# First output group of a pool layer in plain fp32, split in two, with the order of its attention steps and of weight conversions beside the norms changed

### Which function is being tuned?

```python
def pool_layer(x, mem, mem_norm, norm_mix, w_in, w_group, scale, w_mem_kv, w_out, norm_ffn, w_gu, w_down):
    b, s, _ = x.shape
    proj = rmsnorm(x, norm_mix) @ w_in
    u_pool, q_mem = proj[..., :POOL_WIDTH], proj[..., POOL_WIDTH:]      # 768 and 256 wide
    pooled = multiscale_pool(u_pool).reshape(b, s, N_POOL_GROUPS, POOL_GROUP)
    grouped = jnp.einsum("bsgc,gcd->bsgd", pooled, w_group).reshape(b, s, POOL_WIDTH) * scale
    mk, mv = memory_kv(mem, mem_norm, w_mem_kv)
    mem_out = memory_attention(q_mem, mk, mv)                           # 4 heads
    x = x + jnp.concatenate([grouped, mem_out], axis=-1) @ w_out
    return x + swiglu(rmsnorm(x, norm_ffn), w_gu, w_down)
```

### What was edited?

`outa` group 0 is no longer split: its weights and `mixa` are multiplied in plain fp32, chunks 2 to 5 in a step of its own ("early") behind `wg` 0, chunks 0, 1, 6 and 7 in the group. The attention steps come from the general `ticks`, in which each head's B stands in its own step, and not two heads' together. The conversions that stood apart (`oh`, `ol`) are gone, and the conversion of `outa` 1 goes where the general rule places it, with `wg` 1. Beside the norms a conversion is no longer cut in two pieces around the last squares: both halves follow them. At the last pair of the SSM norm the conversion goes ahead of the square, and so does the load of the table for exponential and logarithm.

```diff
@@ -244,7 +244,7 @@
-THREE = [("outa", i) for i in range(4)]
+THREE = [("outa", i) for i in range(1, 4)]
 FOLDED = ("x1", "mem", "mixa", "ffna", "ffnb")
 BRANCHES = ("fox", "mla")
 SOFTMAX = ("fox", "mla", "mema", "memb")
@@ -378,25 +378,9 @@
     st += late("mixa", down("1"))
     st += [("g", "qma", 0), ("ns", "mixa", 3), ("nm", "mixa"), ("g", "pool", 2)]
-    pool = [[("g", "pool", 1)], [("g", "pool", 0), ("pl", 0), ("g", "memkv", 2)], [("g", "wg", 2)], [("g", "wg", 1)],
-            [("g", "wg", 0), ("mh", 2), ("mh", 1), ("oh", "outa", 0)],
-            [("mh", 0), ("ol", "outa", 0), ("mh", 3), ("oh", "outa", 1), ("ol", "outa", 1), ("g", "memkv", 3)]]
-
-    def pooled_layer(heads):
-
-
-        n = len(heads)
-        out = []
-        for t in range(n + 2):
-            out += starts(heads, t)
-            out += [("D", *heads[t - 2])] if t >= 2 and heads[t - 2][1] % 2 else []
-            out += [("C", *heads[t - 1])] if 1 <= t <= n else []
-            if t < n:
-                out += [("B", *h) for h in heads[t:t + 2] if t % 2 == 0] + [("P", *heads[t])]
-            out += pool[t]
-        return out
-
-    st += pooled_layer([("mema", h) for h in range(4)])
+    pool = [[("g", "pool", 1)], [("g", "pool", 0), ("pl", 0), ("g", "memkv", 2)], [("g", "wg", 2)], [("g", "wg", 1), ("mh", 2)],
+            [("g", "wg", 0), ("early",), ("mh", 1)], [("mh", 0), ("g", "memkv", 3), ("mh", 3)]]
+    st += ticks([("mema", h) for h in range(4)], lambda t: pool[t])
     st += late("ffna", [("g", "outa", n) for n in range(4)]) + [("nm", "ffna"), ("ffn", "a")]
     mixb = late("mixb", down("a"))
     for i in range(4):
@@ -534,9 +518,6 @@
 HALVES = {k: n for n, k in enumerate(k for k in LOAD if k[0][:4] == "down" and k[1] % 2 == 0)}
-APART = {s[1:] for s in STEPS if s[0] == "oh"}
-
-
 def split_before():
@@ -545,8 +526,6 @@
     at = {}
     for n, key in BY_SPLIT.items():
-        if key in APART:
-            continue
         g = LAST[BY_SPLIT[n - 2]] if n >= 2 else -1
         before = BY_LOAD.get(LOAD[key] - RING)
         if before is not None and before not in SPLITS:
@@ -1102,6 +1081,25 @@
                               ring[:, u % RING, k * 256 + m * P:k * 256 + (m + 1) * P], mix_sb[:, k, :],
                               start=(m, k) == (0, 0), stop=k == KC - 1, skip_group_check=True)
                 return last
+
+            def first_out(ks):
+
+                g, u = GROUP["outa", 0], LOAD["outa", 0]
+                for m in range(2):
+                    for k in ks:
+                        last = mm(banks[g % RING][:, m * S:m * S + S],
+                                  ring[:, u % RING, k * 256 + m * P:k * 256 + (m + 1) * P], mixa[:, k, :],
+                                  start=(m, k) == (0, 2), stop=k == KC - 1, skip_group_check=True)
+                return last
+
+            def early():
+
+                g, u = GROUP["outa", 0], LOAD["outa", 0]
+                pe.wait_ge(landed[u % RING], 16 * (u // RING + 1))
+                pe.wait_ge(evacuated[g % RING], g // RING)
+                have("wg", 2)
+                have("wg", 1)
+                first_out(range(2, 6))
             def group(stage, i, half=None):
                 g = GROUP[stage, i]
@@ -1202,8 +1200,13 @@
                         last = product(banks[g % RING][:, m * S:m * S + S],
                                        [(W[:, o + j * P:o + (j + 1) * P], pooled[:, r, :]) for j, r in enumerate(NEAR[q])])
                 elif stage == "outa":
-                    pe.wait_ge(mixa_lo, 4)
-                    last = feature3(stage, i, 256, two3, None, (mixa_h, mixa_l))
+                    if i == 0:
+                        have("wg", 0)
+                        pe.wait_ge(headed, O_USE["mema", 1] + 1)
+                        last = first_out((0, 1, 6, 7))
+                    else:
+                        pe.wait_ge(mixa_lo, 4)
+                        last = feature3(stage, i, 256, two3, None, (mixa_h, mixa_l))
                 elif stage == "kk":
                     last = feature3(stage, i, 256, two3, after("mixb") if i == 0 else None, (xn2h, xn2l), half)
                 elif stage == "kv":
@@ -1443,6 +1446,8 @@
                     group(*s[1:], half=0)
                 elif s[0] == "ahead":
                     ahead(*s[1:])
+                elif s[0] == "early":
+                    early()
                 elif s[0] == "ffn":
                     ffn(s[1])
                 elif s[0] == "ns":
@@ -1521,12 +1526,12 @@
                 act.wait_ge(grouped, g + 1)
                 return banks[g % RING], evacuated[g % RING]
-            def high(raw, q, wait_landed, wait_used=None, pieces=(0, 1)):
+            def high(raw, q, wait_landed, wait_used=None):
                 act.wait_ge(*wait_landed)
                 if wait_used is not None:
                     act.wait_ge(*wait_used)
-                for a, e in (halves_of(raw.shape[-1])[m] for m in pieces):
+                for a, e in halves_of(raw.shape[-1]):
                     A(w_hi[:, q % 2, a:e], raw[:, a:e], ACT.Copy).then_inc(hi_ready, 1)
             def head_high(i):
@@ -1535,19 +1540,13 @@
                 a, e = i * SLOT // 4, (i + 1) * SLOT // 4
                 A(w_hi[:, 0, a:e], ring[:, 0, a:e], ACT.Copy).then_inc(hi_ready if i % 2 else head_hi, 1)
-            def splits(g, behind=None, pieces=(0, 1)):
+            def splits(g, behind=None):
                 for key in split_at(g, behind):
                     u, q = LOAD[key], SPLITS[key]
                     if q == 0:
                         continue
                     high(ring[:, u % RING, 0:w[key[0]].shape[-1]], q, (landed[u % RING], 16 * (u // RING + 1)),
-                         used(BY_SPLIT[q - 2]) if q >= 2 else None, pieces)
-
-            def behind(name, piece):
-
-                for g, norm in LAST_PAIR.items():
-                    if norm == name:
-                        splits(g, behind=True, pieces=(piece,))
+                         used(BY_SPLIT[q - 2]) if q >= 2 else None)
             def group(stage, i):
                 if (stage, i) == ("brs", 3):
@@ -1660,10 +1659,8 @@
             def squares(name, i=None):
                 ch, p, _, _ = NORMS[name]
                 src, _, _ = norm_io(name)
-                if i == 0 and name in ("mixa", "mixb", "last") :
+                if i == 0 and name in ("mixa", "mixb", "last") or (name, i) == ("ssm", 3):
                     exp_and_ln()
-                if i == 3:
-                    behind(name, 0)
                 for wait in input_ready(name, i) if (name, i) != ("last", 3) else ():
                     act.wait_ge(*wait)
                 if name in LATE and name not in ("x1", "ssm"):
@@ -1705,7 +1702,9 @@
                     last.then_inc(gained, 1)
                 if i == 3:
                     n["wide"] += 1
-                    behind(name, 1)
+                    for g, norm in LAST_PAIR.items():
+                        if norm == name:
+                            splits(g, behind=True)
             def norm_rstd(s):
@@ -1886,10 +1885,6 @@
                         act.wait_ge(evacuated[g % RING], g // RING + 1)
                     A(flat(mixa_h[:, 2 * s[1]:2 * s[1] + 2, :]), flat(mixa[:, 2 * s[1]:2 * s[1] + 2, :]), ACT.Copy)\
                         .then_inc(mixa_hi, 1)
-                elif s[0] == "oh":
-                    u, q = LOAD[s[1:]], SPLITS[s[1:]]
-                    high(ring[:, u % RING, 0:w[s[1]].shape[-1]], q, (landed[u % RING], 16 * (u // RING + 1)),
-                         used(BY_SPLIT[q - 2]))
                 elif s[0] == "rest":
                     act.wait_ge(rest_in, 32)
                     A(expA[:, :], par[:, par_at["A_log"]:par_at["A_log"] + 2 * SSM_H], ACT.Exp, bias=C("zero"))\
@@ -1915,11 +1910,10 @@
                     ffn(s[1])
                 elif s[0] == "hi":
                     high_parts(*s[1:], -1)
+                    if s[1:] == ("ssm", 3):
+                        splits(GROUP["gate", 11])
                 elif s[0] == "sq":
                     squares(*s[1:])
-                    if s[1:] == ("ssm", 3):
-                        splits(GROUP["gate", 11])
-                        exp_and_ln()
                 elif s[0] == "nm":
                     norm_rstd(s)
                 elif s[0] == "xt":
@@ -1974,16 +1968,14 @@
                 g = GROUP[stage, i]
                 dve.wait_ge(evacuated[g % RING], g // RING + 1)
-            def low(raw, q, it, count, pieces=(0, 1)):
-
-                for m in pieces:
-                    a, e = halves_of(raw.shape[-1])[m]
+            def low(raw, q, it, count):
+
+                for m, (a, e) in enumerate(halves_of(raw.shape[-1])):
                     dve.wait_ge(hi_ready, it * 2 * RING + (2 * count - 1 + m))
                     last = V.tensor_tensor(w_lo[:, q % 2, a:e], raw[:, a:e], w_hi[:, q % 2, a:e], ALU.subtract)
                     if m == 0 and count == 2:
                         last.then_inc(head_low, 1)
```

(22 more changed lines are left out.)

### What does the profiler show before the change?

How to read it: one execution, slowest core, us unless ns; L and a number is a source line. 1 busy time by engine, 2 the same in 40 slices (tenths; PEclk the granted TensorE clock), 3 DMA queues, 4 the chain that set the end, 5 groups by cost and what they waited for, 6 DMA issues and landing times.

```text
span 1089.8 us, 19490 instructions
## 1 busy us (share of the span) xinstructions
PE 1075.3 (99%) x7460; PEld 980.7 (90%) x7460; DVE 818.7 (75%) x1334; ACT 633.5 (58%) x1048; POOL 98.9 (9%) x112
## 2 busy tenths in 40 slices
PE   8999999999999999999999999999999999999997
PEld 8987999999999999988989888888999888888886
DVE  6855898678787999976775888877756447888754
ACT  6666766555746666555534655546667655555453
POOL 0000211046200333300000000000000000000000
PEclk9999999999999999999999999999999999999999
DMA  9445533556455555556626455455743136554551
GB/s 344 150 150 198 198 137 122 180 172 206 156 203 179 194 185 179 205 167 213 223 78 231 159 193 190 168 161 189 247 162 117 39 129 229 189 190 166 162 194 56
DMA packets 33900, 190.99 MB, mean 175 GB/s; under 512 B 3916, under 2 KB 7268, under 8 KB 16676
## 3 DMA queue, kind: packets, MB, share of 16 engines
q1 hardware_dynamic: 33252, 188.95, 49.5%
q10 hardware_dynamic: 576, 1.05, 0.3%
HBM read 187.86 MB, written 2.12 MB: 174 GB/s over the span
## 4 chain that ended last, share of the span: by engine, by line
PE 82%; DVE 10%; issue 4%; ACT 2%; DMA 1%; DVEq 1%; SPq 0%; ACTq 0%
PE bank L1007 31%; PE bank L1018 17%; PE bank L1019 9%; PE bank L1067 4%; DVE acc L2398 3%; PE S L1018 3%; DVE w_lo L1982 3%; PE O L1018 2%; PE T L1018 2%; PE S L1019 2%; PE O L1428 1%; PE bank L1076 1%; PE bank L1101 1%; DVE pr L2378 1%; PE O L1019 1%
## 5 line engine op out<-in xcount | busy, mean ns | idle before, releaser
L1530 ACT ACTIVATE w_hi<-ring 128x1024 fp32r<-128x1024 f32 (+2 forms) x356 | 325.2, 962 | 203.4 <-PE bank L1007 122.7
L1982 DVE TENSOR_TENSOR w_lo<-ring,w_hi 128x1024 fp32r<-128x1024 f32 (+2 forms) x356 | 382.1, 1114 | 75.2 <-ACT w_hi L1530 74.2
L1007 PE MATMUL bank<-xhl,w_hi 128*128 128x256 f32 x1792 | 321.2, 282 | 0.7 <-DVE w_lo L1982 0.6
L1007 PEld LDWEIGHTS bank<-xhl,w_hi 128*128 128x128 f32 x1792 | 273.4, 188 | 4.0 <-issue 3.5
L1007 PE MATMUL bank<-xhl,w_lo 128*128 128x256 f32 x896 | 250.0, 279 | 0.0
L1018 PE MATMUL bank<-hid,w_hi 128*128 128x512 f32 x528 | 183.8, 392 | 1.3 <-DVE w_lo L1982 1.1
L1007 PEld LDWEIGHTS bank<-xhl,w_lo 128*128 128x128 f32 x896 | 168.4, 188 | 0.0
L1019 PE MATMUL bank<-hid,w_lo 128*128 128x256 f32 x528 | 147.6, 280 | 0.0
L1018 PE MATMUL bank<-xhl,w_hi 128*128 128x512 f32 x352 | 124.9, 392 | 0.1
L1018 PEld LDWEIGHTS bank<-hid,w_hi 128*128 128x128 f32 x528 | 99.1, 188 | 24.2 <-issue 1.4
L1019 PE MATMUL bank<-xhl,w_lo 128*128 128x256 f32 x352 | 99.2, 282 | 0.0
(11 more groups left out here) (352 smaller groups left out, 1950.8 us busy)
## 6 DMA issues: line engine op xcount, KB each, us to landing
ring<-w_up SPq DMA_DIRECT2D x22, 1024.0 KB, 4.8
ring<-w_upa SPq DMA_DIRECT2D x22, 1024.0 KB, 4.8
ring<-w_upb SPq DMA_DIRECT2D x22, 1024.0 KB, 4.8
ring<-w_gate SPq DMA_DIRECT2D x12, 1024.0 KB, 4.9
ring<-w_down SPq DMA_DIRECT2D x16, 704.0 KB, 4.1
ring<-w_downa SPq DMA_DIRECT2D x16, 704.0 KB, 4.1
ring<-w_downb SPq DMA_DIRECT2D x16, 704.0 KB, 4.1
ring<-w_xbc SPq DMA_DIRECT2D x6, 1024.0 KB, 5.0
```

The source lines that it names most:

```text
L1007: last = mm(out, lhs, rhs, start=(start and k == 0 and (a, b) == (0, 0)), **kw, stop=(whole and k == ks[-1] and (a, b) == (1, 0)))
L1530: A(w_hi[:, q % 2, a:e], raw[:, a:e], ACT.Copy).then_inc(hi_ready, 1)
L1982: last = V.tensor_tensor(w_lo[:, q % 2, a:e], raw[:, a:e], w_hi[:, q % 2, a:e], ALU.subtract)
```

### How fast was the old version?

| | before |
|---|---|
| median of 3 runs | 1091.13 us (1091.03 to 1091.61) |
| profiled execution | 1091.61 us, span 1089.8 us |
| TensorE matmul busy | 1075.3 us (99%) |
| VectorE busy | 818.7 us (75%) |
| ScalarE busy | 633.5 us (58%) |
| granted TensorE clock | 0.997 |
| DMA | 190.99 MB, 175 GB/s |
| chain that ended last | PE 82%, DVE 10%, issue 4%, ACT 2%, DMA 1% |

### Did it help?

The kernel now needs 0.72% more time.

The changed kernel takes 1099.15 us (median; 1098.84 to 1099.39) against 1091.2 us: ratio 1.0072, 95% interval 1.0059 to 1.0084, so 8.0 us slower. These are the medians of the four rounds in which both kernels ran; over all 24 timings of the changed kernel on record the median is 1098.88 us (1098.47 to 1100.38), 7.7 us above. The profiled execution has a span of 1096.8 us against 1089.8 us.

A forecast was written before the change was run, and what follows sets the result against it. TensorE, busy 1075.3 of 1089.8 us, was taken to bound the kernel. Terms 1.5 + 1.1 + 0.4 + 1.1 + 0.8 = 4.9 us on 1091.1 gave about 1096; predicted 1095.7 us, range 1092.8 to 1098.0.

The forecast's parts named there:

- Plain fp32 for three split products: First output group: 48 split matmuls (5.62 us) become 16 plain fp32 products (7.11 us) on TensorE, +1.5 us.
- SSM norm: Whole weight conversion and table load stand ahead of the last square, so TensorE's sum comes later, +1.1 us.
- Start of the second FFN: First half of the low part now follows the norm's adds, delaying TensorE's second up group, +1.1 us.
- The same move at the other norms: First FFN and second layer's norm, where there is slack: perhaps 0.2 us each.
- Attention in the pool layer: First transpose about 0.4 us sooner, but TensorE may wait some 0.6 us twice; net about +0.8 us, least certain term.
- No gap in which the early half could hide: Around the first output group TensorE has no gap for the early half, so the group's +1.5 us counts.

### Why the prediction had the direction right and the time too low

Forecast were 1095.7 us and a range up to 1098.0; measured were 1099.15 us, 8.0 us above the 1091.2 us of the kernel before. The main cause is the order of work on ScalarE and VectorE, not the new form of the group: with all orders put back and only the plain fp32 group (and its early half) kept, the kernel took 1092.54 us, so the orders cost 6.6 us of the 8.0. They cost time because TensorE, which has next to no slack, now waits at five norms and twice in the pool layer for work that ScalarE and VectorE have put behind something less urgent. The largest single part is the weight conversion that is no longer cut in two around a norm's last squares: put back alone, it brought 3.1 us.

| part of the change | forecast, us | measured by undoing or doing it alone, us |
|---|---|---|
| weight conversion whole behind a norm's last squares | 1.1 + 0.4 | 3.1 |
| SSM norm: conversion and table load ahead of the square | 1.1 | 1.4 (difference of two runs) |
| softmax of each head in its own step | part of 0.8 | 1.5 |
| conversion ahead of the pool projection's eviction | part of 0.8 | 0.7 |
| first output group in plain fp32 | 1.5 | 1.4 |
| sum | 4.9 | 8.1, whole 8.0 |

Two steps failed, the cost of the uncut conversion at the norms without rows (1.6 us too little in the table) and the waits of the pool layer's attention (1.4 us too little). The forecast of 1095.7 us also lies 0.3 us below its own sum: 4.9 us on 1091.1 us is 1096.0 us.

- **Plain fp32 for three split products: right.** On TensorE 16 products in plain fp32 take 7.1 us and 48 split matmuls 5.6 us. Done alone on the kernel before, this made 1092.7 us, 1.4 us more. What it spares ScalarE and VectorE brought nothing that this time shows. The Trainium skill, "FP8 and Floating Point Precision", section "TensorE Precision Notes", counts four passes for true FP32. Four for three would make 5.62 us into 7.5 us, as an estimate from that page; the trace has 7.1 us, a ratio of 1.26. So the direction agrees and the size is somewhat less.
- **SSM norm: right, slightly low.** A conversion of 1.90 us and a table load of 1.28 us ahead of the last square put off the sum that TensorE needs; its gap was 1.24 us.
- **Start of the second FFN: right.** The first half of VectorE's conversion now follows the norm's adds too and puts off the next group by that half. 1.1 us was forecast, and TensorE's gap grew from 0.26 us to 1.41 us.
- **The same move at the other norms: the step that failed.** The prediction gave 0.2 us each to two norms and nothing to the pool layer's. The gaps were 0.49 us at the first FFN, 0.55 us at the pool layer's norm and 0.47 us at the second layer's. At the pool layer's norm VectorE does the adds (0.62 us), the fold of the sums (0.43 us) and both halves (2.28 us) in a row, and ends at 532.56, where TensorE could have gone on at 532.15. At the second layer's norm the profile names no releaser for the next group; by the times it is VectorE's low part of x, which now stands behind the whole conversion and ends 0.1 us before the group starts. The prediction gives rows for one such norm, the second FFN's, and none for the others. With the conversion at the norms cut in two again, and all else of the change kept, the kernel took 1096.02 us, 3.1 us less, or 2.9 us less than the median over all 24 runs of the changed kernel. The gaps make 2.7 us with the second FFN's, and 2.9 us if the two traces are set side by side.
- **Attention in the pool layer: the other step that failed.** A gain of 0.4 us at the first transpose was forecast and there was none: TensorE starts that transpose 0.39 us behind the last matmul ahead of it in both kernels. VectorE's share for the first head waits for that head's own exponentials alone, 1.03 us on ScalarE, and the second head's maximum ran under them. The loss was forecast as two waits of 0.6 us; the trace has 1.16 us ahead of the last head's transpose, and 0.71 us ahead of the early half (the part of the first output group that is multiplied ahead of the rest). With the two heads' softmax together again the kernel took 1097.6 us (1.5 us less), with the weight conversion of the second output group one group later 1098.42 us (0.7 us less). They are separate: the first run kept the wait ahead of the early half, the second the one ahead of the transpose.
- **No gap in which the early half could hide: right.** With all orders put back, the kernel with the early half took 1092.54 us and the one with the group in one piece 1092.7 us.

The idea that a wait beside a norm only stands in for one that would come later was tested and fell. TensorE is 98 to 99% busy, and here each gap was paid in full: with both changes beside the norms undone the kernel took 1094.59 us, 4.6 us less (4.3 us less than the median over all runs of the changed kernel), where TensorE had lost 4.2 us at the five norms.

The terms are good to a few tenths, since they are differences of medians whose single times spread by 0.6 to 1.9 us. From the 1098.88 us of all 24 runs of the changed kernel, the three terms taken by undoing are 2.9, 1.3 and 0.5 us, and the sum is 7.5 us of 7.7 us. The share of the conversion ahead of the pool projection's eviction, 0.5 to 0.7 us, is the least certain by the time; the wait that it removed was 0.71 us.

### What carries over to other kernels?

Where one engine is nearly always busy, the helpers' busy shares (58% and 75% here) did not tell what a reordering costs: it cost, at each place, the end of the helpers' row of work less the time at which the busy engine wants it. That has to be worked out at every place that the edit touches, not at one. Cutting a conversion in two around an urgent piece of work was worth its first half less the slack behind it: all of the 1.15 us of a half at the second FFN, where there was no slack, and about 0.6 us at three norms that had some. Doing a part of a group early brought nothing here, as TensorE had no idle time for it to fill; look for that idle time in the trace first.
